# Input projection in plain fp32 products, convolved features before values, norms beside the value products

### What does this kernel compute?

```python
shift, scale, gate = ada_modulation(c, p['ada_w'][l, 0], p['ada_b'][l, 0])
h = rmsnorm(x, p['norm_w'][l, 0]) * (1 + scale) + shift
z = h @ w_in
gq, gk, gv, glr, gr, qkv, ga, gb, gg = jnp.split(z, offs, axis=-1)
la = jax.nn.log_sigmoid((glr @ w_alpha + b_alpha).astype(jnp.float32)) / GLA_TAU
xc = jnp.concatenate([conv_hist.astype(qkv.dtype), qkv], axis=1)
conv = jax.nn.silu(sum(xc[:, i:i + L, :] * conv_w[i] for i in range(CONV_W)))
q2, k2, v2 = jnp.split(conv, [GDN_H * GDN_DK, 2 * GDN_H * GDN_DK], axis=-1)
q2 = l2norm(to_heads(q2, GDN_H).astype(jnp.float32)) * GDN_DK ** -0.5
k2 = l2norm(to_heads(k2, GDN_H).astype(jnp.float32))
beta = jax.nn.sigmoid(gb.astype(jnp.float32)).transpose(0, 2, 1)
```

### Which lines change?

The features are kept once, as `hT` in plain fp32, written by ScalarE (even slices) and VectorE (odd slices). The projection multiplies them with the ring's weights directly, one `matmul` per slice. The splits and their buffers are gone, and a ring chunk comes free when its products are done. The order is now q and k, low-rank gate, small gates (feature-major, then transposed), the convolved features, the values with the squares' sums between their tiles, and both output gates. The buffers of the output gates go from 2 to 4.

```diff
-AB_TURNS = [("ab", 0), ("ab", 1), ("mod", 1, 0), ("ab", 2), ("ab", 3), ("mod", 1, 1), ("ab", 4), ("mod", 1, 2), ("ab", 5), ("mod", 1, 3),
-            ("ab", 6), ("mod", 1, 4), ("ab", 7), ("mod", 1, 5), ("ab", 8), ("mod", 1, 6), ("mod", 1, 7)]
+AB_TURNS = [("ab", 0), ("ab", 2), ("ab", 3), ("mod", 1, 0), ("ab", 5), ("mod", 1, 1), ("ab", 6), ("mod", 1, 2), ("ab", 7), ("mod", 1, 3),
+            ("ab", 1), ("mod", 1, 4), ("ab", 4), ("mod", 1, 5), ("ab", 8), ("mod", 1, 6), ("mod", 1, 7)]
...
-                for k in range(KT):
+                for k in range(0, KT, 2):
                     for c, tok in parts:
-                        ins = nc.scalar.activation(hh[:, k, tok], xT[:, k, tok], ACT.Identity, scale=aff[:, 1, c, k:k + 1], bias=aff[:, 0, c, k:k + 1])
-                    ins.then_inc(hh_ready, 1)
+                        nc.scalar.activation(hT[:, k, tok], xT[:, k, tok], ACT.Identity, scale=aff[:, 1, c, k:k + 1], bias=aff[:, 0, c, k:k + 1])
...
+                for k in range(1, KT, 2):
                     for c, tok in parts:
-                        ins = nc.vector.tensor_scalar(full[:, k % 2, tok], xT[:, k, tok], aff[:, 1, c, k:k + 1], aff[:, 0, c, k:k + 1], ALU.mult, ALU.add)
-                    ch(ins)
-                    dve.wait_ge(hh_ready, k + 1)
-                    nc.vector.tensor_tensor(hl[:, k, :], full[:, k % 2, :], hh[:, k, :].bitcast(F32), ALU.subtract).then_inc(hl_ready, 1)
+                        nc.vector.tensor_scalar(hT[:, k, tok], xT[:, k, tok], aff[:, 1, c, k:k + 1], aff[:, 0, c, k:k + 1], ALU.mult, ALU.add)
...
+                def product(out, terms):
+                    for k, (lhsT, rhs) in enumerate(terms):
+                        ins = nc.tensor.matmul(out, lhsT, rhs, start=k == 0, stop=k == KT - 1)
+                    return ins
...
+                def squares_sum(f):
+                    pe.wait_ge(sq_ready, f + 1)
+                    halves(N_FM + f, P, lambda out, tok: nc.tensor.matmul(out, g.c(K_ONE, P), sq[:, f % 2, tok], start=True, stop=True))
+
                 fm_unit(0, 0)
                 fm_unit(1, 2)
-                tm(2, 0)
-                tm(3, NT)
-                cond.chunk(pe, 0)
-                fm_unit(4, 4)
+                fm_unit(2, 4)
+                fm_unit(3, 5)
                 pe.wait_ge(fm_free, 5)
                 pe.wait_ge(par_here, 176)
                 for j in range(2):
-                    halves(5 + j, P, lambda out, tok: nc.tensor.matmul(out, wal[:, j * P:(j + 1) * P], lrT[:, tok], start=True, stop=True))
-                tm_unit(5, lambda t: zs[0:width(t), t, :], None).then_inc(gab_done, 1)
-                cond.chunk(pe, 1)
-                tm(6, 2 * NT)
-                tm(7, 3 * NT)
-                cond.chunk(pe, 2)
+                    halves(6 + j, P, lambda out, tok: nc.tensor.matmul(out, wal[:, j * P:(j + 1) * P], lrT[:, tok], start=True, stop=True))
+                cond.chunk(pe, 0)
+                pe.wait_ge(fm_free, 6)
+                for t in range(NT):
+                    last = nc.tensor.transpose(zs[0:width(t), t, :], gabT[:, t * P:t * P + width(t)], g.c(K_ID, 2 * NH, 2 * NH))
+                last.then_inc(gab_done, 1)
                 for u in range(6):
-                    fm_unit(8 + u, 7 + 2 * u)
+                    fm_unit(4 + u, N_QKV + 2 * u)
                     if u % 2:
-                        cond.chunk(pe, 3 + u // 2)
-                tm(14, 4 * NT)
-                tm(15, 5 * NT)
+                        cond.chunk(pe, 1 + u // 2)
+                for j in range(2 * NT):
+                    tm_tile(10 + j // NT, j)
+                    if 0 < j < 9:
+                        squares_sum(j - 1)
+                cond.chunk(pe, 4)
+                for j in range(2 * NT, 6 * NT):
+                    tm_tile(10 + j // NT, j)
+                    if j == 4 * NT - 1:
+                        cond.chunk(pe, 5)
                 for i in (6, 7):
                     cond.chunk(pe, i)
-                for f in range(8):
-                    i = N_FM + f
-                    pe.wait_ge(sq_ready, f + 1)
-                    halves(i, P, lambda out, tok: nc.tensor.matmul(out, g.c(K_ONE, P), sq[:, f % 2, tok], start=True, stop=True))
```

More of the change, by code:

```diff
@@ L381, in phase_front @@
 @phase
-def phase_front(g, hh, hl):
+def phase_front(g, hT):
     nc = g.nc
@@ L397, in phase_front @@
         aff = sb("aff", [P, 2, 2, KT])
-        full = sb("full", [P, 2, TOK])
         ps = ctx.enter_context(nc.psum_tensor("fr_ps", [3 * STRIP, 2, 512], F32))
@@ L402, in phase_front @@
         (c_here, pads_set, silu_done, mod_mm, bias_here, mod_sum, mod_out, const_here, nw_here, aff_here, ss_set, xn_ready, tp_done, xT_ready,
-         aff_ready, hh_ready, hl_ready) = map(sem, (
+         aff_ready) = map(sem, (
              "c_here", "pads_set", "silu_done", "mod_mm", "bias_here", "mod_sum", "mod_out", "const_here", "nw_here", "aff_here", "ss_set", "xn_ready",
-             "tp_done", "xT_ready", "aff_ready", "hh_ready", "hl_ready"))
+             "tp_done", "xT_ready", "aff_ready"))
         batches = ((0, 1), (2, 3, 4))
@@ L519, in _ @@
                 dve.wait_ge(xT_ready, NT)
-                for k in range(KT):
-                    if k >= 2:
-                        dve.wait_ge(hl_ready, k - 1)
+                for k in range(1, KT, 2):
                     for c, tok in parts:
-                        ins = nc.vector.tensor_scalar(full[:, k % 2, tok], xT[:, k, tok], aff[:, 1, c, k:k + 1], aff[:, 0, c, k:k + 1], ALU.mult, ALU.add)
-                    ch(ins)
-                    dve.wait_ge(hh_ready, k + 1)
-                    nc.vector.tensor_tensor(hl[:, k, :], full[:, k % 2, :], hh[:, k, :].bitcast(F32), ALU.subtract).then_inc(hl_ready, 1)
+                        nc.vector.tensor_scalar(hT[:, k, tok], xT[:, k, tok], aff[:, 1, c, k:k + 1], aff[:, 0, c, k:k + 1], ALU.mult, ALU.add)
                 g.done(ch, "dve")
@@ L677, in phase_ab_project @@
 @phase
-def phase_ab_project(g, a, hh, hl):
+def phase_ab_project(g, a, hT):
     nc, io = g.nc, g.io
@@ L693, in phase_ab_project @@
         ge = sb("gab_e", [P, NT, 2 * NH])
-        silu = sb("silu_out", [P, 2, 256])
+        GB = 4
+        silu = sb("silu_out", [P, GB, 256])
         cw = sb("conv_w", [P, 12, CW])
@@ L700, in phase_ab_project @@
         sq = laz
+        gabT = lae[0:2 * NH, 0, :]
         z = ctx.enter_context(nc.psum_tensor("ab_z", [P, 2, 2, 512], F32))
@@ L709, in phase_ab_project @@
              "hist_out", "sq_ready", "rn_ready", "l2_done"))
[L710 to L718, removed]
+        units = ([(wat[0], 0, 256), (wat[0], 256, 512), (wat[2], 0, GLR), (wat[3], 0, 2 * NH)]
+                 + [(wat[5 + u // 2], 256 * (u % 2), 256 * (u % 2) + 256) for u in range(6)]
+                 + [(wat[(1, 4, 8)[u // 2]], 256 * (u % 2), 256 * (u % 2) + 256) for u in range(6)])
+        g.free_when.update({wat[0]: (fm_done, 4), wat[2]: (fm_done, 5), wat[3]: (fm_done, 6)})
+        g.free_when.update({wat[5 + u]: (fm_done, 12 + 4 * u) for u in range(3)})
+        g.free_when.update({wat[(1, 4, 8)[u]]: (tm_done, 2 * NT * (u + 1)) for u in range(3)})
+        silu_used = [sem(f"silu_used{b}") for b in range(GB)]
+        N_QKV, N_FM = 8, 20
         with nc.Block() as block:
@@ L748, in halves, with unit @@
                     product(z[0:m, i % 2, 1, 0:TOK - 256], slice(256, TOK)).then_inc(fm_done, 1)
+                def unit(u):
+                    n, a_, b_ = units[u]
+                    return g.chunk(pe, n)[:, :, a_:b_]
+                def product(out, terms):
+                    for k, (lhsT, rhs) in enumerate(terms):
+                        ins = nc.tensor.matmul(out, lhsT, rhs, start=k == 0, stop=k == KT - 1)
+                    return ins
                 def fm_unit(u, i):
-                    wh, wl = split.get(pe, u)
-                    n = wh.shape[2]
+                    w = unit(u)
+                    n = w.shape[2]
                     for f in range(-(-n // P)):
@@ L756, in fm_unit, with tm_tile @@
                         halves(i + f, cols.stop - cols.start, lambda out, tok: product(
[L757 to L771, removed]
+                            out, [(w[:, k, cols], hT[:, k, tok]) for k in range(KT)]))
+                def tm_tile(u, j):
+                    w = unit(u)
+                    t = j % NT
+                    tok = slice(t * P, t * P + width(t))
+                    if j >= 2:
+                        pe.wait_ge(tm_free, j - 1)
+                    product(zt[0:width(t), j % 2, 0:256], [(hT[:, k, tok], w[:, k, :]) for k in range(KT)]).then_inc(tm_done, 1)
+                def squares_sum(f):
+                    pe.wait_ge(sq_ready, f + 1)
+                    halves(N_FM + f, P, lambda out, tok: nc.tensor.matmul(out, g.c(K_ONE, P), sq[:, f % 2, tok], start=True, stop=True))
                 fm_unit(0, 0)
                 fm_unit(1, 2)
-                tm(2, 0)
-                tm(3, NT)
-                cond.chunk(pe, 0)
```

(128 more changed lines are left out.)

### What did one profiled run look like?

How to read it: one execution, slowest core, us unless ns; L and a number is a source line. 1 busy time by engine, 2 the same in 40 slices (tenths; PEclk the granted TensorE clock), 3 DMA queues, 4 the chain that set the end, 5 groups by cost and what they waited for, 6 DMA issues and landing times. The chain is left out here.

```text
span 2482.7 us, 30584 instructions
## 1 busy us (share of the span) xinstructions
PE 1954.5 (79%) x12533; PEld 1197.0 (48%) x12533; DVE 662.2 (27%) x1514; ACT 481.3 (19%) x921; POOL 122.2 (5%) x165
## 2 busy tenths in 40 slices
PE   4899938768475989898982789999964989898980
PEld 1899925767474434343430545656852334343420
DVE  2225335334644010010103313434433001010103
ACT  4233352212320000000001522323220000000003
POOL 0000000210000000000000000000000000000000
PEclk7889956888785999999996798889786999999995
DMA  7243470235433699999895310000261899999984
GB/s 293 59 158 125 159 24 7 85 127 196 168 127 131 254 429 397 429 391 426 369 428 219 116 63 35 1 34 34 88 253 46 349 408 406 412 402 411 398 356 171
DMA packets 129819, 557.68 MB, mean 225 GB/s; under 512 B 42920, under 2 KB 75512, under 8 KB 103824
## 3 DMA queue, kind: packets, MB, share of 16 engines
q1 hardware_dynamic: 115664, 535.62, 55.7%
q0 software_dynamic: 11520, 17.85, 2.0%
q10 hardware_dynamic: 2496, 2.23, 0.3%
HBM read 541.65 MB, written 38.12 MB: 234 GB/s over the span
## 5 line engine op out<-in xcount | busy, mean ns | idle before, releaser
L1948 PE MATMUL ex_p<-ring,ex_xT 128*64 128x512 f32 (+1 forms) x1024 | 477.4, 624 | 64.1 <-DMA second<-in_moe_w 61.4
L1948 PE MATMUL ex_p<-second,ex_xT 128*64 128x512 f32 (+1 forms) x1024 | 473.4, 620 | 0.0
L1948 PEld LDWEIGHTS ex_p<-ring,ex_xT 128*64 128x64 f32 (+1 forms) x1024 | 157.6, 157 | 365.0 <-issue 361.5
L2011 DVE TENSOR_TENSOR ex_gm<-ex_s,ex_p 128x512 f32<-128x512 f32 x40 | 27.5, 688 | 890.2 <-issue 858.1
L1964 PE MATMUL ex_py<-ring,ex_gT 128*64 128x512 f32 (+1 forms) x512 | 230.1, 603 | 33.0 <-DVE ex_gT L2015 17.2
L1964 PE MATMUL ex_py<-second,ex_gT 128*64 128x512 f32 (+1 forms) x512 | 230.4, 604 | 6.3 <-DVE ex_gT L2015 6.3
L1948 PEld LDWEIGHTS ex_p<-second,ex_xT 128*64 128x64 f32 (+1 forms) x1024 | 156.8, 156 | 61.1 <-issue 61.1
L1995 ACT COPY ex_y<-ex_py 128x1024 f32<-128x1024 f32 x40 | 40.5, 1012 | 701.9 <-PE ex_py L1964 701.9
L1964 PEld LDWEIGHTS ex_py<-ring,ex_gT 128*64 128x64 f32 (+1 forms) x512 | 75.1, 152 | 160.3 <-issue 132.2
L230 PE MATMUL ab_z<-ab_hh,ab_wh 128*128 128x288 f32 (+3 forms) x272 | 80.0, 294 | 25.8 <-DVE ab_wl L264 25.8
L230 PE MATMUL out_py<-out_wh,out_oh 128*128 128x256 f32 (+1 forms) x320 | 92.6, 289 | 1.9 <-DVE out_ol L1575 1.8
(11 more groups left out here) (423 smaller groups left out, 3147.2 us busy)
## 6 DMA issues: line engine op xcount, KB each, us to landing
ring<-in_moe_w SPq DMA_DIRECT2D x96, 2048.0 KB, 15.3
second<-in_moe_w SPq DMA_DIRECT2D x96, 2048.0 KB, 18.2
ring<-in_ada_w SPq DMA_DIRECT2D x32, 1536.0 KB, 8.0
ring<-in_ab_w_in SPq DMA_DIRECT2D x7, 2048.0 KB, 8.1
cb_y<-yrow SPq DMA_DIRECT2D x16, 512.0 KB, 9.9
xres<-x SPq DMA_DIRECT2D x12, 512.0 KB, 2.7
mod<-mod SPq DMA_DIRECT2D x12, 512.0 KB, 7.8
x<-xres SPq DMA_DIRECT2D x12, 512.0 KB, 9.1
```

The source lines that it names most:

```text
L1948: last = nc.tensor.matmul(out[r, :], xT[:, b % 2, q, r], wk[:, q, :], start=q == 0, stop=q == KT - 1)
L2011: nc.vector.tensor_tensor(gm[:], s[:], p3[:], ALU.mult).then_inc(gm_ready, 1)
```

### How long did it take before?

| what | value |
|---|---|
| time, median of 3 runs | 2490.45 us (2482.88 to 2495.97) |
| profiled execution: time, span | 2484.91 us, 2482.7 us |
| TensorE busy, share of the span | 1954.5 us, 79% |
| granted TensorE clock, mean | 0.863 |
| ring DMA of `ab_w_in` chunks: first issue | 54.18 us |
| ring DMA of `ab_w_in` chunks: median time from issue to landing | 8.1 us |
| first and last start of a split product into `ab_z` | 72.1 and 270.3 us |
| TensorE busy between 304 and 339 us | 16.01 us, clock 0.58 |
| TensorE clock from 135 to 148 us and from 148 to 160 us | 0.65 and 0.50 |
| first work of the next phase | 351.04 us |

### Did it help?

Slower: a run takes 1.3% more time than it did.

| kernel | median | against the kernel before |
|---|---|---|
| before | 2487.81 us (4 runs) | |
| changed | 2519.61 us (2514.47 to 2522.41, 4 runs) | 1.013 (1.0102 to 1.0158) |

The change makes the kernel 1.3% slower, outside the range of the prediction.

A forecast was written before the change was run, and what follows sets the result against it. TensorE was taken to bound the projection, with a norm tail paced by ScalarE. The terms -10 + 55 - 26 - 37 + 14 = -4 us gave 2486 us, 8 times in 10 between 2472 and 2501.

The forecast's parts named there:

- conditioning, stores and later phases stay as they are: Everything outside the changed projection work: claimed to keep its time, so it adds nothing to the -4 us.
- norm tail: Squares' norms after the TensorE stream, paced by ScalarE, 304.8 to 341.9 us: claimed to go, 37 us gained.
- the sum of -4: All terms of the forecast added: -10 + 55 - 26 - 37 + 14 = -4 us.
- The start: Before the first product, at 72.14 us: features ready near 60, weights near 62.3, so 10 us gained.
- The plain products: Projection's wide products on TensorE: 235 us in plain fp32 against 180 split, 55 us more.
- narrow products of the small gates: 8-column products with their half-clock stretch: about 21 us saved, and 5 more in the value products after them.
- 55 - 26 + 14 = 43: TensorE's stream: wide products 55 us more, narrow ones 26 less, norms beside the values 14 more.
- The strongest rival: 256-column plain products paced by weight loads, TensorE some 8% slower over 235 us: 2506 us; slower side's chance 0.15.
- The norms beside the values: Norms beside the value products: 7 us of TensorE products, about 7 more from ScalarE's 5.2 us a tile against 4.35.

### Why was the prediction wrong?

**What made the kernel slower.** Forecast were 4 us less, 2486 us, with a range of 2472 to 2501; measured were 2519.6, 1.3% more than before. Six scattered stores of the convolution history stand in the DMA issuing order behind the phase's last weight load. In the kernel before they were issued at 305.5 us and lay beside 37 us of norms. The change moved the norms beside the value products, so the stores, now issued at 327.3, ran alone: they took 31 us to issue and had landed only at 373.6 us, from 340 to 360 us no engine computed, and the next phase started at 374.3 instead of 351.0. With the stores issued at 206.6 the changed kernel takes 1.0001 of the time before, with its own order 1.013. With the stores left out of both kernels the ratio between them is 1.0001. The stores take about as long in both kernels, 44 and 46 us from the first issue to the last landing; what differs is when they start.

**The step that failed** was the sentence that conditioning, stores and later phases stay as they are. By it the norm tail's 37 us came off in full, though something longer lay under it. The rows that show it were in the trace of the kernel before: 28.6 us of issuing the stores from 305.5 on, and SyncE waiting 3.1 us for the last of them after all norms were done. With the norm tail gone, what followed the computing took 46.8 us instead of 8.5, 38 us that the sum of -4 did not have. The sum treated the tail as one chain of ScalarE, and asked only what ended it, not what would end last once the norms were gone.

**The start: right.** Ten us were forecast to be gained at the start, from the features held once and the weights' landing at 62.3. The first product came at 61.59 instead of 72.14, and it waited for the ring's DMA.

**The plain products: right.** The later layer's plain product, 1.68 ns a column, gave 132 us for 18 feature tiles and 103 for 30 token tiles; measured were 7.4 and 3.46 us each, 133 and 104. A split product starts every 120 ns for 272 columns on average, 0.44 ns a column, so three of them (1.33) are cheaper on TensorE than one plain product. Dropping the splits frees ScalarE, VectorE and the front of the stream, and costs TensorE some 55 us on the wide products. Against that went the narrow products of the small gates, put at 21 us and 5 more behind them. The 21 are in the trace of the kernel before (137.8 to 158.8). The 5 are not, and what follows is no value product: the conditioning products right behind took 3.6 us instead of 1.9, and the gate products after them ran at their full rate from 162.7 on. As a whole TensorE's stream, from its first product to the end of conditioning, went from 232.8 to 265.0 us, 32 more, where 55 - 26 + 14 = 43 were forecast. Of the 11 between them, 7 are a wait for ScalarE that did not come (see the norms, below). The Trainium skill, page "FP8 and Floating Point Precision", section "TensorE Precision Notes", says that true fp32 goes through the array in four passes. The ratio 1.68 / 0.44 = 3.8 of this case is near it.

**The strongest rival** named, that the 256-column plain products would be paced by their weight loads and TensorE be some 8% slower, did not happen: a 256-column product took 3.46 / 8 = 0.43 us, as the columns give.

**The norms beside the values: too dear.** The norms beside the value products were put at 14 us. Of these, 7 were the squares' sums on TensorE, which took 7.4. The other 7 were for ScalarE needing 5.2 us a tile against TensorE's 4.35. ScalarE's turns took 4.95 and TensorE's 4.37, but no row shows TensorE held: the lag of 0.6 us a tile over eight tiles, 4.6 us, fits into the two result buffers and the conditioning products behind the tenth tile. TensorE ended at 326.6, the rows' sum at 327.5, where a forecast of 4 us less meant 338.5 for it. The end of computing thus came 15 us sooner, and even with the stores left out only 9.2 of them reached the next phase, since the rows then took 12.1 us from their issue to it instead of 5.9.

**The later phases did not stay.** Without the history's stores the changed kernel enters the next phase 9.2 us sooner and ends at the same time. The losses are in two later stretches of unchanged code, in each of five profiled kernels with plain products: 3 to 8 us in the inverses of the second mixer and 2 to 8 in the first experts. This was not foreseen, and its cause is not settled. It is the second step that failed, by the same sentence of the prediction.

### What carries over to other kernels?

Before taking out a tail, list everything else that runs under it, the DMA queues above all, and ask what the end would be without it; work that "costs nothing" may do so only because of the tail. In these kernels stores of single elements did best early in the issuing order, where neither a phase's end nor another engine's stores through few buffers stood right behind them. Three F32R products of a split cost TensorE less than one plain fp32 product here (1.33 against 1.68 ns a column), so dropping the split can pay only by what it frees on other engines and at the start. What the new order would bring with the splits kept, no run here tried.

### What did the runs show of the hardware?

- Six stores of 1536 separate 4-byte elements each held SyncE's issuing for 31 us in the changed kernel, and the last had landed 46 us after the first was issued. From 340 to 360 us, with hardly anything else to move, the DMA engines showed 1 GB/s and a share of 1.57 in the profile's count.
- While they ran, 128 KB stores that ScalarE issued took 15.5 us to land (median of four) instead of 1.8. Moving the scattered stores forward by 32 us made the kernel before 1.3% slower, though no engine waited for the scattered stores themselves.
- Identical later phases took 3 to 8 us longer (inverses of the second mixer) and 2 to 8 us longer (first experts) in every profiled kernel that had the changed projection than in those that had the old one; the cause is open.
